# Tanh gates, a spread product ahead of the low weights, later output rounding, earlier end copies

**Trace summary.** The page is one execution under the profiler, slowest core; times in us unless marked ns, Lnnn a source line. Parts: engine busy times, 40 slices in busy tenths (PEclk is TensorE's granted clock), DMA queues, the critical chain, the costliest instruction groups (busy, mean ns, idle before and its releaser), DMA issues.

```text
span 3283.6 us, 49474 instructions
## 1 busy us (share of the span) xinstructions
PE 3246.1 (99%) x18769; PEld 2836.5 (86%) x18769; DVE 2387.8 (73%) x3047; ACT 1341.4 (41%) x1809; POOL 611.4 (19%) x514
## 2 busy tenths in 40 slices
PE   8999999999999999999999999999999999999999
PEld 4888888888888888888888899999888889999988
DVE  4877857868787635556778877866888886875887
ACT  3222233212232224333536455356645445446643
POOL 2212322202321130002223220000223230000122
PEclk9999999999999999999999999999999999999999
DMA  6645514645265433334665664435666665443664
GB/s 227 204 153 172 160 46 135 201 140 186 89 199 172 135 99 94 90 103 145 198 177 167 195 182 146 123 117 146 184 191 178 195 183 161 122 122 110 195 196 147
DMA packets 863528, 507.66 MB, mean 155 GB/s; under 512 B 15093, under 2 KB 843569, under 8 KB 863345
## 3 DMA queue, kind: packets, MB, share of 16 engines
q1 hardware_dynamic: 862976, 503.74, 51.5%
q0 software_dynamic: 368, 1.38, 0.1%
HBM read 504.01 MB, written 1.05 MB: 154 GB/s over the span
## 4 chain that ended last, share of the span: by engine, by line
PE 92%; DVE 4%; ACT 2%; issue 1%; SPq 0%; DMA 0%; DVEq 0%; ACTq 0%
PE bank L661 18%; PE bank L663 18%; PE bank L662 18%; PE bank L659 17%; PE bank L657 10%; PE bank L656 2%; PE bank L1112 2%; DVE wlo_all L1508 1%; PE bank L776 1%; PE bank L966 1%; ACT whi_all L1179 1%; DVE t_full L1682 1%; PE bank L1005 1%; PE bank L1010 0%; PE bank L907 0%
## 5 line engine op out<-in xcount | busy, mean ns | idle before, releaser
L1508 DVE TENSOR_TENSOR wlo_all<-raw,whi_all 128x1024 fp32r<-128x1024 f32 (+3 forms) x768 | 1007.0, 1313 | 493.2 <-ACT whi_all L1179 490.7
L1179 ACT CAST whi_all<-raw 128x1024 fp32r<-128x1024 f32 (+3 forms) x768 | 834.4, 1090 | 896.6 <-PE bank L663 563.8
L661 PE MATMUL bank<-xn_two,whi_all 128*128 128x512 f32 (+1 forms) x2592 | 894.0, 345 | 2.9 <-DVE xn_two L1674 2.6
L663 PE MATMUL bank<-xn_two,wlo_all 128*128 128x512 f32 (+1 forms) x2592 | 872.5, 337 | 0.0
L662 PE MATMUL bank<-xn_two,whi_all 128*128 128x512 f32 (+1 forms) x2592 | 872.5, 337 | 0.0
L659 PE MATMUL bank<-xn_two,whi_all 128*128 128x512 f32 x1540 | 549.3, 396 | 0.0
L661 PEld LDWEIGHTS bank<-xn_two,whi_all 128*128 128x128 f32 x2592 | 491.4, 190 | 55.3 <-issue 4.3
L662 PEld LDWEIGHTS bank<-xn_two,whi_all 128*128 128x128 f32 x2592 | 491.5, 190 | 51.0 <-issue 0.7
L663 PEld LDWEIGHTS bank<-xn_two,wlo_all 128*128 128x128 f32 x2592 | 490.9, 189 | 51.5
L657 PE MATMUL bank<-xn_two,wlo_all 128*128 128x256 f32 x1760 | 455.7, 279 | 1.0 <-DVE xn_two L1674 0.9
L2148 POOL CAST h_two<-silu_g 128x256 f32 (+1 forms) x176 | 202.7, 1152 | 1339.8 <-DVE silu_g L1740 771.6
(11 more groups left out here) (323 smaller groups left out, 4280.1 us busy)
## 6 DMA issues: line engine op xcount, KB each, us to landing
raw<-in_ffn_w_in SPq DMA_DIRECT2D x176, 512.0 KB, 3.7
raw<-in_w_in SPq DMA_DIRECT2D x168, 512.0 KB, 3.7
ada_w<-in_ada_w SPq DMA_DIRECT2D x128, 512.0 KB, 3.7
raw<-in_ffn_w_gate SPq DMA_DIRECT2D x88, 512.0 KB, 3.7
raw<-in_ffn_w_up SPq DMA_DIRECT2D x88, 512.0 KB, 3.8
raw<-in_ffn_w_down SPq DMA_DIRECT2D x32, 768.0 KB, 5.1
raw<-in_ret_w_in SPq DMA_DIRECT2D x48, 512.0 KB, 3.9
raw<-in_ffn_w_out SPq DMA_DIRECT2D x32, 768.0 KB, 5.2
```

Source lines behind the costliest of these rows:

```text
L661: pe.matmul(o, whi[s][:, k, :], hi, start=(k == 0), stop=False)
L663: return pe.matmul(o, wlo[s][:, k, :], hi, start=False, stop=(k == ks - 1))
L1179: act.copy(whi[s][:, 0:ks, :], raw[s][:, 0:ks, :]).then_inc(hi_done[s], 1)
L1508: tt(wlo[s][:, 0:ks, :], raw[s][:, 0:ks, :], whi[s][:, 0:ks, :].bitcast(F32), ALU.subtract).then_inc(lo_done[s], 1)
```

**Old kernel.**

| what | value |
|---|---|
| median of three runs | 3284.49 us (3283.39 to 3285.36) |
| the profiled execution's own time | 3285.39 us |
| its span | 3283.6 us |
| TensorE busy | 3246.1 us, 99% |
| VectorE busy | 2387.8 us, 73% |
| ScalarE busy | 1341.4 us, 41% |
| GpSimd busy | 611.4 us, 19% |
| mean DMA rate | 155 GB/s |
| chain that ended last | PE 92%, DVE 4%, ACT 2%, issue 1% |

**Task.**

```python
h = rmsnorm_2(x, mix_norm[l])
hq, hf, hi, hg, aq, ak, av, ga, gb = jnp.split(h @ w_in[l], split_idx, axis=-1)
o_a = hgrn2_chunk_scan(silu(hq), 1 - f, hi, log(f))      # f from sigmoid(hf)
o_a = rms(o_a) * hgrn_out_norm[l] * jax.nn.silu(hg)
y_a = o_a @ w_branch_a[l]
# attention: softmax over keys per group, groups blended by their sums
y_b = o_b @ w_branch_b[l]
merged = jax.nn.sigmoid(ga) * y_a + jax.nn.sigmoid(gb) * y_b
x = x + merged @ w_out[l]
x = x + 0.5 * swiglu_2(rmsnorm_2(x, ffn2_norm[l]), ffn2_w_in[l], ffn2_w_out[l])
```

**Change tried.** The gates become tanh(x/2), and a factor 1 + tanh is formed where the gate is applied, with 0.5 at the residual. The recurrence's product with its spread moves into VectorE's unit, ahead of that unit's low weights. The step hout comes last among the side work of its units, behind the heads' turn_probs. ScalarE rounds weights ahead of the evacuation in att_qk, hi and att_v too. At the end ScalarE no longer goes through the last round of the final stream, and the last chunk is turned into banks 0 and 1.

```diff
--- before.py
+++ after.py
@@ -196,6 +196,9 @@
         steps.append(("ffn", dict(tag=tag, f=count["ffn"], T=T, mod=mod, norm=nrm)))
         count["ffn"] += 1
         count["src"] = tag + "dn1"
+
+
+    SPREAD_AT = (2, 3, 5, 6)
 
     def mixer_order():
 
@@ -236,14 +239,15 @@
         put(HG + 1, "hsum", 0)
         put(HG + 1, "hroot", 0)
         for j in range(4):
-            put(HG + (2, 3, 5, 6)[j], "hspread", j)
+            put(HG + SPREAD_AT[j], "hspread", j)
             put(HG + 8 + 2 * j, "hgate", j)
-            put(HG + 9 + 2 * j, "hout", j)
         for hh in range(AH):
             u = HG + 2 + 5 * hh
             for d, kind in ((0, "scores"), (0, "maxima"), (1, "probs"), (2, "scale"), (4, "turn_probs"), (5, "attend"),
                             (5, "attended")):
                 put(u + d, kind, hh)
+        for j in range(4):
+            put(HG + 9 + 2 * j, "hout", j)
         for (ph, it, s), items in zip(units, side):
             yield "unit", ph, it, s
             yield from items
@@ -870,10 +874,8 @@
 
                 for k in {3: (0, 1), 4: (2, 3), 5: (4,), 6: (5,), 7: (6, 7)}.get(slot, ()):
                     pe.wait_ge(*chunk_ready(final_src, k))
-                    if k == DC - 1:
-                        pe.wait_ge(out_ready, 2)
                     for t in range(2):
-                        b, c = (4 + 2 * t + k // 4, k % 4) if k < DC - 1 else (4 + 2 * t, 0)
+                        b, c = (4 + 2 * t + k // 4, k % 4) if k < DC - 1 else (t, 0)
                         pe.transpose(bank[b][:, c * P:(c + 1) * P], x2[:, k, t * P:(t + 1) * P], ident[:])\
                             .then_inc(out_t, 1)
 
@@ -1182,6 +1184,8 @@
                 late = late_behind.get(name)
 
                 def body(r, ahead, it):
+                    if name == final_src and ahead is None:
+                        return
                     for s in range(SLOTS):
                         act.wait_ge(mm_done[s], r + 1)
                         if weights_first:
@@ -1377,8 +1381,10 @@
                         act.nop().then_inc(bank_free[s], 1)
                     return evacuate
                 def take_gates(s, k, r):
+
+
                     dst = gates_a[:, k, :] if k < DC else gates_b[:, k - DC, :]
-                    act.activation(dst, bank[s][:, 0:SEQ], ACT.Sigmoid).then_inc(bank_free[s], 1)
+                    act.activation(dst, bank[s][:, 0:SEQ], ACT.Tanh, scale=0.5).then_inc(bank_free[s], 1)
                 def take_query(s, k, r):
                     act.wait_ge(bank_free[s], r + 2)
                     act.activation(g_q[:, k, :], g_q[:, k, :], ACT.Silu).then_inc(hg["qf"], 1)
@@ -1400,7 +1406,7 @@
                     p = phases[f"{ph}{l}"]
                     r = p["first"] + it
                     act.wait_ge(mm_done[s], r + 1)
-                    if ph in ("hq", "hf"):
+                    if ph in ("hq", "hf", "att_qk", "hi", "att_v"):
                         split_hi(s, r + 1, p["ks"] if it + 1 < p["rounds"] else next_ks[p["name"]])
                         takes[ph](s, SLOTS * it + s, r)
                         return
@@ -1491,7 +1497,7 @@
                     if n == 2 and t == 0:
                         continue
                     act.wait_ge(out_t, OUT_TURNED[n])
-                    b = 4 + 2 * t + n % 2
+                    b = 4 + 2 * t + n if n < 2 else t
                     act.copy(tok_out[:, t, c0 * P:c1 * P], bank[b][:, 0:(c1 - c0) * P])\
                         .then_inc(out_last if n == 2 else out_ready, 1)
 
@@ -1888,9 +1894,12 @@
                         dve.wait_ge(root_copied, a["norm"]["copy"])
                         tt((g_q if ph == "hq" else g_pr)[:, k, :], bank[s][:, 0:SEQ], root_sb,
                            ALU.mult).then_inc(bank_free[s], 1)
+                    if ph == "hg" and k in SPREAD_AT:
+                        times_spread(SPREAD_AT.index(k))
                     if ph == "br_b":
                         after_act("gates", 2 + it, s)
-                        tt(gates_b[:, k, :], bank[s][:, 0:SEQ], gates_b[:, k, :], ALU.mult).then_inc(bank_free[s], 1)
+                        stt(gates_b[:, k, :], gates_b[:, k, :], 1.0, bank[s][:, 0:SEQ], ALU.add, ALU.mult)\
+                            .then_inc(bank_free[s], 1)
                     split_lo(s, r + 1, p["ks"] if it + 1 < p["rounds"] else next_ks[p["name"]])
 
                 def apply(k):
@@ -2021,7 +2030,7 @@
                     dve.wait_ge(hg["rt"], l + 1)
                     dve.reciprocal(g_rr[:], g_rr[:]).then_inc(hg["rr"], 1)
 
-                def hspread(j):
+                def times_spread(j):
                     two = slice(2 * j, 2 * j + 2)
                     if j == 0:
                         dve.wait_ge(hg["oe"], 4 * l + 4)
@@ -2045,7 +2054,7 @@
                        oa_hi[:, 2 * j:2 * j + 2, :].bitcast(F32), ALU.subtract).then_inc(hg["olo"], 1)
 
                 steps_ = dict(unit=unit, root=root_, rope=rope, maxima=maxima, probs=probs, attended=attended,
-                              keys=keys, decay=decay, totals=totals, keep=keep, hroot=hroot, hspread=hspread,
+                              keys=keys, decay=decay, totals=totals, keep=keep, hroot=hroot,
                               hgate=hgate, hout=hout, apply=apply)
                 for kind, *args in mixer_order():
                     if kind in steps_:
@@ -2064,7 +2073,7 @@
                     it, s = divmod(k, SLOTS)
                     r = p["first"] + it
                     dve.wait_ge(mm_done[s], r + 1)
-                    tt(m_t[k % 2][:], bank[s][:, 0:SEQ], gates_a[:, k, :], ALU.mult).then_inc(bank_free[s], 1)
+                    stt(m_t[k % 2][:], gates_a[:, k, :], 1.0, bank[s][:, 0:SEQ], ALU.add, ALU.mult).then_inc(bank_free[s], 1)
                     dve.wait_ge(bank_free[s], r + 2)
                     tt(m_f[k % 2][:], m_t[k % 2][:], gates_b[:, k, :], ALU.add).then_inc(hg["mf"], 1)
                     if k == DC - 1:
@@ -2074,7 +2083,7 @@
                     if k < DC - 1:
                         low_merged(k)
                 low_weights(DC - 1)
-                stream(f"wout{l}", lambda it, s, r: residual(x2, s, SLOTS * it + s, SEQ, lambda k, st: 1.0), True)
+                stream(f"wout{l}", lambda it, s, r: residual(x2, s, SLOTS * it + s, SEQ, lambda k, st: 0.5), True)
 
             do = dict(first=do_first, norm=do_norm, ffn=do_ffn, fourier=do_fourier,
                       retention=do_retention, mixer=do_mixer)
@@ -2082,7 +2091,7 @@
                 do[kind](a)
             c0, c1 = OUT_PARTS[2]
             dve.wait_ge(out_t, OUT_TURNED[2])
-            dve.tensor_copy(tok_out[:, 0, c0 * P:c1 * P], bank[4][:, 0:(c1 - c0) * P]).then_inc(out_last, 1)
+            dve.tensor_copy(tok_out[:, 0, c0 * P:c1 * P], bank[0][:, 0:(c1 - c0) * P]).then_inc(out_last, 1)
 
 
         @block.gpsimd
```

**Estimate beforehand.** TensorE, busy in 99% of the span at full clock, was taken as the bound, so only its idle time could be won. 2.2 + 2.0 + 0.8 + 2.0 + 0.5 = 7.5 us, 7.2 expected: 3277.3 us, range 3274.3 to 3281.3.

**After the run.** About level: a run takes 0.36% less time than it did.

The changed kernel takes 3273.86 us (median of 8 runs, 3271.16 to 3275.40) against 3285.63 us for the kernel before in runs on the same chip: ratio 0.9964, 95% interval 0.9955 to 0.9972. That is 11.8 us faster, outside the range of 3274.3 to 3281.3 us. The forecast started from 3284.49 us, the median of three runs; the eight runs of the kernel before that stand beside the changed one have 3285.63 us.

What follows compares the result with a forecast made beforehand.

Steps and rivals of the forecast that it cites:

- The gate stage: Three TensorE waits in the mixers, at turned spread, attention output and scaled probabilities, should go: 2.2 + 2.0 + 0.8 us.
- the scaled probabilities: Gate stage: TensorE's wait for them, 0.8 us, should go if the tangent stays in the exponential's table.
- the spread's wait: Gate stage: the turned spread waits 1.1 us per layer for a VectorE product behind low weights; 2.2 us should go.
- the copies of the second head's turned probabilities: Gate stage: the attention output waits 2.1 us in all for copies of turned probabilities; nearly all should go, 2.0 us.
- The projections: Ahead of the gate stage: weights rounded earlier, VectorE's subtractions nearly 0.5 us earlier; 1 us per layer, 2.0 us, an estimate.
- the wait for the decay products: Mixers: TensorE's wait for VectorE's decay products should shrink as subtractions come earlier; within the estimated 1 us per layer.
- The end: Last transposes wait for a copy though data was there; last copies and last output transfer come about 0.5 us earlier.
- the outputs' rounding held the copied probabilities: Gate stage, second layer: ScalarE waits 0.93 us for VectorE, then rounds a finished output for 0.62 us, ahead of the copies.
- the tangent needs no load behind the exponential: Gate stage: the condition that the hyperbolic tangent stays in the exponential's table, for the 0.8 us of scaled-probabilities waits.
- two loads per head would fall out ahead of the scaling: Gate stage, ScalarE: with the tangent in the exponential's table, two table loads per head go, saving the 0.8 us wait.
- The way to the other side: Early weight rounding holds banks, the spread's product holds low weights: 4 us new waits per layer, 3292 us; slower 0.04.

**Why the prediction had the direction and missed the size.**

The prediction was 3277.3 us, a gain of 7.2; the gain was 11.8 us. The waits that it named were among the ones that went. Three terms of its sum were too small, and two of its reasons were not the whole ones.

The main cause of the measured gain is that TensorE stalls less in the two mixers: 10.9 us, measured between the first mixer's first query activation and the second mixer's last merged result (1121.4 us before, 1110.5 after). The end of the kernel gave 1.4 us more.

- **The gate stage, forecast at 2.2 + 2.0 + 0.8 = 5.0 us, was worth 7.6.** With the product put back behind the low weights the mixers took 2.7 us more. With the sigmoid gates and the early rounding of outputs both put back they took 4.9 us more. The failed step is taking the idle time of the wait rows for the price of a wait. A matmul that is followed after 0.12 us in a full stream is shown 0.28 us long, so each stall is about 0.16 us longer than its idle row: the spread's was 1.27 us where the row says 1.11, and those for the scaled probabilities 0.37 where the rows say 0.2. Behind the spread's wait and behind the copies' the second matmul came 0.10 us later as well. Measured by the starts of TensorE's matmuls, before against after, both layers together, the spread's wait cost 2.8 us, that for the copies of the second head's turned probabilities 2.6, and those for the scaled probabilities 1.5. The third head's copies cost 0.5 us, which the sum had at nothing: the stall of 0.27 us in each layer has no row and shows only in a matmul of 484 ns among others of 379. The Trainium skill, page "Perfetto Trace Analysis", section "Per-instruction lifecycle: what the profiler-reported window actually captures", says that the profiler estimates a matmul's end from the instruction's size rather than observing it; the 0.28 us shown beside starts 0.12 us apart agree with that.
- **The projections, forecast at 2.0 us as an estimate, were worth 3.3.** With the weights rounded behind the evacuation again the mixers took 3.3 us more. The mechanism was right: with the rounding first, VectorE's subtractions start earlier, and the wait for the decay products falls from 1.8 to 0.8 us. But that wait, the one named, gave only 1.0 us. The wait of the recurrence's first products for VectorE's step keys, listed at 1.3 us in all, vanished, since that step stands behind a subtraction as well; the wait ahead of the turning of values fell from 1.4 to 0.8 us; and 0.5 us came ahead of a spread, where no row stands.
- **The end, forecast at 0.5 us, was worth about 1.4.** The prediction counted the wait of the last transposes alone. With the old end put back, the last transfer was issued 1.6 us after VectorE's last sum, against 0.9 us, and took 2.9 us to land, against 2.1; with the old end all three output transfers are issued within 1.7 us, with the new one the first leaves 11 us before the second. The time to landing was a term that the sum had at nothing.
- **That the outputs' rounding held the copied probabilities was right, but moving it was not the only way to free them.** With that rounding put back alone the mixers lost 0.5 us; with the sigmoid put back alone, 1.6 us and no long wait for the copies. With both put back they lost 4.9 us, and the wait of 1.0 us in each layer returned. Each part alone takes the long wait away: the one by order, the other because ScalarE comes to the rounding that holds the copies 1.4 us earlier (10.69 us after the second layer's first gate with the tangent, 12.12 with the sigmoid, both with the early rounding).
- **That the tangent needs no load behind the exponential was right.** Twelve loads of 1.28 us went. The Trainium skill, page "ScalarE: Activation LUTs", section "Table sets: the hidden batching unit", lists tanh in the set of exp and sigmoid in another; the trace agrees, with a load ahead of each sigmoid that follows an exponential before and none ahead of the tangents that do after. That two loads per head would fall out ahead of the scaling was right for the third and fourth heads alone: in the second the load ahead of the exponential stays, and one falls out. And 15.4 us off ScalarE bought TensorE 4.4 us where the outputs are rounded early, but only 1.6 us beside the other parts; ScalarE is busy 41% of the span and mostly waits for TensorE.
- **The way to the other side did not come.** Rounding weights ahead of the evacuations made no new wait for a bank, and the spread's product ahead of the low weights none for weights: nowhere in the mixers did the distance between two of TensorE's starts grow by over 0.02 us.

The profiled execution of the changed kernel is 14.2 us shorter than that of before, but 1.9 us of this lie ahead of the first mixer, where nothing was changed and the granted clock differs (0.87 against 0.92 between 505 and 525 us, 0.89 against 1.00 between 1245 and 1260 us).

**What to carry to other kernels.**

On an engine that is busy 99% of the span, price a wait by the distance between the starts on both sides of it, less that distance where nothing waits; idle time taken from modelled ends was too small here by the matmul's shown tail, 0.16 us, at every wait looked at. Where two parts of a change bear on one wait, undo each alone and both together: what the two cost together beyond their single costs is a wait that either part takes away. For the time of the end, follow the last output through its issue and its landing, and let earlier parts of the output leave as soon as they are ready.

**What the runs showed of the hardware.**

The last output transfer of 128 KB landed 2.1 us after its issue behind a transfer of 384 KB, and 2.9 us after it where one of 512 KB had been issued within the same 1.7 us as well; it was 2.1 to 2.2 us in the six traces with the new end and 2.9 in the two with the old one. A table load cost ScalarE 1.30 us from start to start (2976.02 to 2977.32 us) in the gate stage of the kernel before, with nothing idle around it.
